# A transformer chain on one core: the end of the first mixing stage reordered, and the 512-column product of W_high with both parts of h in all four feed-forward stages

### Which function is being tuned?

```python
def _swiglu(x, w_gate, w_up, w_down):
    return (jax.nn.silu(x @ w_gate) * (x @ w_up)) @ w_down

# first_block
f = _swiglu(_rmsnorm(x, ffn1_pre_g), ffn1_w_gate, ffn1_w_up, ffn1_w_down)    # stage 0
x = x + 0.5 * _rmsnorm(f, ffn1_post_g)
h = _rmsnorm(x, mix_pre_g)
...                                                       # two kinds of attention, 8 heads each
x = x + _rmsnorm(heads @ w_out, mix_post_g)               # end of the first mixing stage
f = _swiglu(_rmsnorm(x, ffn2_pre_g), ffn2_w_gate, ffn2_w_up, ffn2_w_down)    # stage 1
x = x + 0.5 * _rmsnorm(f, ffn2_post_g)
# second_block, layer 0 and 1: a mixer, then
x = x + swiglu(rms_norm(x, ffn_norm[layer]), w_gate, w_up, w_down)           # stages 2 and 3
```

### Which lines change?

`BOTH` now names items 2 to 20 in each stage; before it was 2 to 8 and 14 to 20 in stage 0, 14 to 20 in stage 1, 10 to 20 in stage 2 and 2 to 20 in stage 3. The up product is no longer multiplied by the row factor: it stays in the product up to the down sum, and is applied there, row by row, in `post_ffn`, `gained` and `plain_x`. At the end of the first mixing stage TensorE's units, ScalarE's and VectorE's splits and squares come in another order, the split of the first feed-forward item is cut into halves, and filler products stand between the transposes of x.

```diff
-BOTH = (((2, 8), (14, 20)), ((14, 20),), ((10, 20),), ((2, 20),))
+BOTH = (((2, 20),),) * 4
...
             wait_unit(pe, 0, 8)
             out_unit(0, 0, 0, range(4), pair_out)
+            pe.wait_ge(s["ropT_evac"], 7)
+            out_unit(0, 0, 1, range(4), pair_out)
             pair_transposes(7)
             pair_values(6)
-            pe.wait_ge(s["ropT_evac"], 7)
-            out_unit(0, 0, 1, range(4), pair_out)
+            for t in range(TT):
+                out_unit(0, 1, t, (4, 5), pair_out)
             pair_values(7)
-            for ks in ((4, 5), (6,), (7,)):
+            for k in (6, 7):
                 for t in range(TT):
-                    out_unit(0, 1, t, ks, pair_out)
+                    out_unit(0, 1, t, (k,), pair_out)
...
             transposes(2, 0, 0)
             transposes(2, 0, 1)
+            fill(6, 0)
             transposes(2, 1, 0)
+            fill(3, 0)
             ffn(1, 2, lambda: transposes(2, 1, 1))
...
+            def gu_high_half(g, w):
+                wait_used(act, g - 2)
+                act.wait_ge(gu_loaded[g % 2], loaded(g))
+                ws = slice(w * 1024, w * 1024 + 1024)
+                nc.scalar.activation(gu[0][:, g % 2, ws], gu_raw[:, g % 2, ws], ACT.Copy) \
+                  .then_inc(s["half_high" if w == 0 else "gu_high"], 1)
... post_ffn
-                                         ACT.Square, accum_out=st["pss"][:, t:t + 1]).then_inc(s["psq_done"], 1)
+                                         ACT.Square, scale=st["rinv"][:, t:t + 1],
+                                         accum_out=st["pss"][:, t:t + 1]).then_inc(s["psq_done"], 1)
... ScalarE, end of the mixing stage
             pair_pT_out(7)
+            out_high(0, 0)
             pair_high(6)
             pair_high(7)
-            out_high(0, 0)
             out_high(0, 1)
             warm_sqrt()
             post_mix_square(0)
-            out_high(0, 2)
             post_mix_square(2)
+            gu_high_half(FFN_ITEM[1], 0)
+            gu_high_half(FFN_ITEM[1], 1)
             post_mix_square(1)
... VectorE, a feed-forward item
-                    if not both:
-                        nc.vector.tensor_tensor(prod_s[:, h, :], rB[:, :], up[:, 0:SEQ], ALU.mult) \
-                          .then_inc(s["up_scaled"], 1)
-                    else:
+                    up_sum = up[:, 0:SEQ]
+                    if both:
+                        up_sum = prod_s[:, h, :]
                         dve.wait_ge(s["up_rest"], nth)
-                        nc.vector.tensor_tensor(prod_s[:, h, :], up[:, 0:SEQ], prod_s[:, h, :], ALU.add) \
-                          .then_inc(s["up_sum"], 1)
+                        nc.vector.tensor_tensor(up_sum, up[:, 0:SEQ], up_sum, ALU.add).then_inc(s["up_sum"], 1)
                         dve.wait_ge(s["up_sum"], nth)
-                        nc.vector.tensor_tensor(prod_s[:, h, :], prod_s[:, h, :], rB[:, :], ALU.mult) \
-                          .then_inc(s["up_scaled"], 1)
                     dve.wait_ge(s["silu_ready"], plain(G0 + 1))
-                    dve.wait_ge(s["up_scaled"], plain(G0 + 1))
-                    nc.vector.tensor_tensor(prod_s[:, h, :], sil_s[:, h, :], prod_s[:, h, :],
+                    nc.vector.tensor_tensor(prod_s[:, h, :], sil_s[:, h, :], up_sum,
... gained, after a feed-forward stage (plain_x alike, with x added)
+                    i = nc.vector.scalar_tensor_tensor(postw[:, t, hs], bank(k), st["rinv"][:, t:t + 1],
+                                                       gpost[:, p % 2, hs], ALU.mult, ALU.mult)
... VectorE, end of the mixing stage
             pair_low(6)
+            out_low(0, 0)
             pair_low(7)
-            out_low(0, 0)
             out_low(0, 1)
             dve.wait_ge(s["gpost_loaded"], 32)
             dve.wait_ge(s["psq_done"], 3)
             gained(1, 0)
-            out_low(0, 2)
             dve.wait_ge(s["psq_done"], 4)
             gained(1, 2)
+            dve.wait_ge(s["half_high"], 1)
+            gu_low_half(FFN_ITEM[1], 0)
+            dve.wait_ge(s["gu_high"], FFN_ITEM[1] + 1)
+            gu_low_half(FFN_ITEM[1], 1)
             dve.wait_ge(s["psq_done"], 5)
             gained(1, 1)
             row_factor(1, 0)
             normed_x(1, 0)
             normed_x(1, 1)
+            dve.wait_ge(s["psq_done"], 6)
+            gained(1, 3)
             row_factor(1, 1)
             normed_x(1, 2)
-            dve.wait_ge(s["psq_done"], 6)
-            gained(1, 3)
             normed_x(1, 3)
```

More of the change, by code:

```diff
@@ L298, in build @@
             "ident_loaded", "first_loaded", "first_high", "first_low", "filler_set",
-            "sq_done", "std_ready", "last_half", "rinv_ready", "rB_psum", "rB_ready", "hT_psum", "hT_high", "hT_low",
-            "gate_scaled", "up_scaled", "gate_sum", "up_sum", "gate_rest", "up_rest", "gelu_done", "vfree",
+            "sq_done", "std_ready", "last_half", "half_high", "rinv_ready", "rB_psum", "rB_ready", "hT_psum", "hT_high", "hT_low",
+            "gate_scaled", "gate_sum", "up_sum", "gate_rest", "up_rest", "gelu_done", "vfree",
             "gu_high", "gu_split", "dn_high", "dn_split",
@@ L1816, in gained @@
                 t, hs = half_of(k)
-                nc.vector.tensor_tensor(postw[:, t, hs], bank(k), gpost[:, p % 2, hs], ALU.mult) \
-                  .then_inc(s["gained"], 1)
+                if p % 2:
+                    i = nc.vector.tensor_tensor(postw[:, t, hs], bank(k), gpost[:, p % 2, hs], ALU.mult)
+                else:
+                    i = nc.vector.scalar_tensor_tensor(postw[:, t, hs], bank(k), st["rinv"][:, t:t + 1],
+                                                       gpost[:, p % 2, hs], ALU.mult, ALU.mult)
+                i.then_inc(s["gained"], 1)
             def row_factor(p, t):
@@ L1838, in plain_x @@
                 wait_bank(dve, p, k)
-                nc.vector.tensor_tensor(x[:, t, hs], x[:, t, hs], bank(k), ALU.add).then_inc(s["x_ready"], 1)
+                if p % 2:
+                    i = nc.vector.tensor_tensor(x[:, t, hs], x[:, t, hs], bank(k), ALU.add)
+                else:
+                    i = nc.vector.scalar_tensor_tensor(x[:, t, hs], bank(k), st["rinv"][:, t:t + 1], x[:, t, hs],
+                                                       ALU.mult, ALU.add)
+                i.then_inc(s["x_ready"], 1)
             def after_ffn(p):
```

### What does the profiler show before the change?

One profiled execution on the slowest core, in us unless ns is written; L12 is line 12 of the kernel. 1 busy time (PEld: TensorE's weight loads), 2 busy tenths in 40 slices (PEclk: granted clock), 3 DMA queues, 4 the chain that ended last, 5 costly groups with the idle time before them and its releaser, 6 DMA issues.

```text
span 1095.3 us, 19670 instructions
## 1 busy us (share of the span) xinstructions
PE 1076.9 (98%) x7532; PEld 965.7 (88%) x7532; DVE 796.7 (73%) x1117; ACT 577.0 (53%) x792; POOL 209.7 (19%) x222
## 2 busy tenths in 40 slices
PE   9999999999999999999999999999999999999997
PEld 8889989898789999888998999888999888888886
DVE  5866676886679876776775898677658558777674
ACT  6545444667666334455685643454443565544453
POOL 0006000031059996000000497000000000000000
PEclk9999999999999999999999999999999999999999
DMA  7865455342346655453344655554434235645541
GB/s 261 293 240 200 173 176 209 116 154 78 115 154 232 208 200 196 174 177 124 127 150 154 227 215 177 194 203 173 173 117 157 97 133 180 224 172 179 205 153 39
DMA packets 36520, 189.73 MB, mean 173 GB/s; under 512 B 3825, under 2 KB 4593, under 8 KB 21617
## 3 DMA queue, kind: packets, MB, share of 16 engines
q1 hardware_dynamic: 34160, 181.48, 46.4%
q10 hardware_dynamic: 2016, 6.43, 1.8%
q0 software_dynamic: 288, 1.05, 0.3%
HBM read 187.90 MB, written 1.05 MB: 173 GB/s over the span
## 4 chain that ended last, share of the span: by engine, by line
PE 90%; DVE 4%; ACT 4%; issue 1%; DMA 1%; SPq 0%; ACTq 0%; DVEq 0%
PE ps L585 21%; PE ps L539 19%; PE ps L532 16%; PE ps L618 9%; PE ps L535 8%; PE ps L720 5%; PE ps L559 2%; PE ps L640 1%; DVE gu_low L1650 1%; ACT gu_high L1077 1%; PE ps L673 1%; PE ps L968 1%; DMA gu_raw<-in_wgu 1%; PE ps L491 1%; PE ps L704 1%
## 5 line engine op out<-in xcount | busy, mean ns | idle before, releaser
L532 PE MATMUL ps<-hT,gu_high 128*128 128x512 f32 x736 | 261.8, 398 | 0.0
L539 PE MATMUL ps<-hT,gu_high 128*128 128x256 f32 x1216 | 220.7, 283 | 0.0
L535 PE MATMUL ps<-hT,gu_low 128*128 128x256 f32 x736 | 206.6, 281 | 0.0
L1779 DVE TENSOR_TENSOR gu_low<-gu_raw,gu_high 128x2048 fp32r<-128x2048 f32 x83 | 194.8, 2347 | 5.3 <-ACT gu_high L1173 5.1
L539 PEld LDWEIGHTS ps<-hT,gu_high 128*128 128x128 f32 x1216 | 191.8, 192 | 2.6
L1173 ACT ACTIVATE gu_high<-gu_raw 128x2048 fp32r<-128x2048 f32 x84 | 160.5, 1911 | 33.9 <-PE ps L539 32.6
L539 PE MATMUL ps<-hT,gu_low 128*128 128x256 f32 x608 | 172.0, 283 | 0.0
L532 PEld LDWEIGHTS ps<-hT,gu_high 128*128 128x128 f32 x736 | 138.3, 188 | 34.1 <-issue 0.3
L535 PEld LDWEIGHTS ps<-hT,gu_low 128*128 128x128 f32 x736 | 139.0, 189 | 1.8
L1149 ACT ACTIVATE ffn_s<-ffn_s 128x256 f32<-128x256 f32 x88 | 36.8, 418 | 168.3 <-DVE ffn_s L1734 113.8
L539 PEld LDWEIGHTS ps<-hT,gu_low 128*128 128x128 f32 x608 | 116.6, 192 | 0.0
(11 more groups left out here) (315 smaller groups left out, 1845.7 us busy)
## 6 DMA issues: line engine op xcount, KB each, us to landing
gu_raw<-in_wgu SPq DMA_DIRECT2D x126, 1024.0 KB, 4.8
dn_raw<-in_wdn SPq DMA_DIRECT2D x88, 512.0 KB, 5.3
x<-in_x SPq DMA_DIRECT2D x2, 512.0 KB, 5.4
gu_raw<-in_wgu SPq DMA_DIRECT2D x2, 512.0 KB, 6.0
scratch<-in_glu ACTq DMA_DIRECT2D x1, 1024.0 KB, 6.6
scratch<-in_biasM ACTq DMA_DIRECT2D x1, 1024.0 KB, 5.7
out_x<-scratch SPq DMA_DIRECT2D x4, 256.0 KB, 2.6
s5in<-in_s5in ACTq DMA_DIRECT2D x1, 768.0 KB, 4.3
```

The source lines that it names most:

```text
L532: nc.tensor.matmul(out, gu[0][:, sl, o:o + P], hT_both[:, k, :, :].rearrange("p a s -> p (a s)"), start=k == 0, stop=False)
L535: i = nc.tensor.matmul(out[:, 0:SEQ], gu[1][:, sl, o:o + P], hT[0][:, k, :], start=False, stop=k == KC - 1)
L539: i = nc.tensor.matmul(out[:, 0:SEQ], gu[pw_][:, sl, o:o + P], hT[px][:, k, :], start=(pw_, px, k) == (0, 0, 0), stop=(pw_, px, k) == (1, ...
L1779: nc.vector.tensor_tensor(gu[1][:, sl, :], gu_raw[:, sl, :], gu[0][:, sl, :], ALU.subtract).then_inc(s["gu_split"], 1)
```

### How long did it take before?

| what | before |
|---|---|
| median of 3 runs | 1096.35 us (1096.2 to 1097.5) |
| profiled execution: time, span | 1097.15 us, 1095.3 us |
| TensorE busy | 1076.9 us, 98% |
| VectorE, ScalarE, GpSimd busy | 796.7, 577.0, 209.7 us |
| chain that ended last | PE 90%, DVE 4%, ACT 4%, issue 1%, DMA 1% |
| DMA | 189.73 MB, 173 GB/s |

### What was expected?

The prediction took TensorE to set the time where the change acts. Its terms, 1096.35 - 2.6 - 1.3 - 1.0 + 0.3, gave about 1091.7 us; it forecast 1091.5 us, between 1088.5 and 1094.0.

### Faster or slower?

Change in run time: -0.2%.

The changed kernel takes 1094.21 us (median of 11 runs, 1093.77 to 1096.19), the kernel before 1096.42 us (11 runs, 1096.0 to 1097.63): a ratio of 0.998, 95% interval 0.9973 to 0.9988. It is 2.2 us faster, where 4.9 us were forecast, and it lies just outside the range of 1088.5 to 1094.0 us.

What follows compares the result with a forecast made beforehand.

Steps and rivals of the forecast that it cites:

- the room on VectorE: Feed-forward loops beside a busy GpSimd: one more VectorE operation of 0.4 us leaves over 1 us an item free.
- the clock at the start of stage 1: Start of the feed-forward stage after the first mixing stage: fillers keep TensorE at full rate, saving about 1 us.
- The moved row factor: Four post-stages: a few VectorE operations become slightly longer as the factor moves there, an allowance of 0.3 us.
- The slower outcome that I named: Stages 1 and 2: splits half a microsecond late in 20 items, TensorE waits, about 1102 us; chance of slower 0.05.
- The gain of an item: Feed-forward loops, stages 0 to 2: the wide form saves some 0.1 us an item, 2.6 us over 26 items.
- The wait ahead of the last transposes: End of the first mixing stage: the new order hides all of TensorE's 1.27 us wait for the last pair's probabilities.

### Why was the prediction wrong?

The direction was right, and so were several terms; the size was not, as the gain was 2.2 us and not 4.9. The step that failed first is the room on VectorE: in stage 1 the wide items (one 512-column product for both parts of h in place of two of 256) ran into a VectorE that GpSimd slows down. That lost 1.2 us there, and only because the row factor had been moved off the up product was it not far more: with the factor put back the kernel took 1100.74 us, a ratio of 1.0029 to the kernel before, and with the list of wide items as the sole change 1102.88 us, ratio 1.0052, slower than before. It is not the whole miss: without this loss the gain would have been some 3.4 us (2.2 + 1.2, an estimate). Most of the rest is the term of 1.0 us that I gave to the clock at the start of stage 1, which the trace of the kernel before had and, by the clocks of its executions (below), its median hardly did. My terms also add up to 1091.75 us, and I wrote 1091.5 without a reason.

- **Room on VectorE: this step failed.** I wrote that one more VectorE operation of 0.4 us leaves over 1 us an item free, from 71.90 us of work in a stretch of 91 us, and so put the loss at nothing. That is a mean over two different stretches: between 340 and 375 us VectorE was busy for 32.30 of 35 us in the kernel before. Three items of stage 1 took 9.11, 8.74 and 8.50 us in place of 8.39. With GpSimd's operations there cut to a sixteenth of their columns, which leaves out most of their values, all were back at 8.39, stage 1 was 1.2 us shorter, and the kernel took 1093.21 us, ratio 0.9962. One operation was also not all that the wide form brings: VectorE stands some 0.8 us an item waiting for ScalarE's copy of up's right half, behind the silu.
- **The moved row factor: counted only as a cost of 0.3 us, and that is the larger miss in reading.** It takes one operation an item off VectorE. The wide form adds two, the sums of the halves of gate and of up, as the wide items of the kernel before show:

```profile
442.36 0.42 DVE L1738 TENSOR_TENSOR ffn_s<-ps,ffn_s 128x256 f32<-128x256 f32 x1
...
445.19 0.42 DVE L1757 TENSOR_TENSOR ffn_s<-ps,ffn_s 128x256 f32<-128x256 f32 x1 [1.95 <-ACT ffn_s L1161]
```

So my "one operation more" was right only as a balance of two things that I had not counted, which is luck. Items of stages 1 and 2 together are 8.3 us shorter with the factor moved than with it put back. It did cost something as well: the mixing stages behind stages 0 and 1 became 0.26 and 0.27 us longer, as the run with the factor put back shows (112.60 and 104.65 us against 112.86 and 104.91).
- **The slower outcome that I named came true in the kernel with only the list changed.** I priced it at 1102 us, and 1102.88 was measured there. The mechanism is the one I named, TensorE waiting for late splits; that the price fits is luck in part, as I had half a microsecond in each of 20 items, and the loss was 5.5 us in stage 1 and 3.0 in stage 2, up to 1.6 us in single items. I put it aside as unlikely for the whole change, and that holds only with the factor moved.
- **The gain of an item: right, slightly low.** The wide item takes 8.39 us against 8.50, and 26 items give 3.0 us, where I had 2.6. Stages 0 and 2 gained 0.75 and 0.91 us as they should.
- **The wait ahead of the last transposes: right.** TensorE's wait of 1.27 us for the last pair's probabilities is gone, and the first mixing stage is 1.38 us shorter (1.64 with the row factor put back).
- **The clock at the start of stage 1: right in the trace, wrongly charged to the median.** The slow products that I meant the fillers to speed up were the granted clock at its lower level (1.2 GHz for some 3 us, after 4.5 us in which TensorE had only 12 transposes to do); the fillers keep it at 2.4 GHz there, and the start of the stage is 0.99 us shorter. Without them, in the changed kernel, the fall is back and the start takes 14.31 us. The fall is in the trace of the kernel before; with only the list of wide items changed, the same order at that place and no fillers, it is not, and the start takes 13.10 us. The rows, first of the kernel before and then of that one (granted clock third from the end):

```profile
312.00:314.00 2.00, 2.00 (x12) 2.00 (x11) 1.13 (x2) 1.18 (x1) 1.57 (x6) 0.50 0.66 252
...
312.00:314.00 2.00, 2.00 (x19) 2.00 (x19) 1.13 (x2) 1.94 (x4) 1.66 (x5) 1.00 0.76 254
```

So the fall is not in every execution. The eleven of the kernel before lie in two groups, six at 1096.00 to 1096.42 us and five at 1097.12 to 1097.63; the profiled one, at 1097.15 us with a mean granted clock of 0.996 of full speed, is of the upper group, and the median of 1096.42 is of the lower. Of the 41 further executions of this kernel beside the experiments, the 12 with a mean clock of 0.996 or less all took 1097.24 us or more, and 17 of the 19 with 0.998 or more took 1097.08 or less. Little of the 1.0 us was therefore in the median; how much exactly was not measured. As an estimate, the differences between the two traces sum to -1.9 us with 13.10 us for the start of stage 1 in the kernel before, and without the start of the kernel, which varies; the medians differ by 2.2. Fillers alone in the kernel before gained nothing (ratio 1.0008): in that order they delay the transposes by 0.94 us.
- **What I did not have:** 0.71 us at the start (22.57 to 23.28 us to the first down product in eight kernels, and 22.59 in the changed kernel without fillers, whose start is the same, so it varies from run to run), and 0.47 us after the last product. There ScalarE's first square starts 1.12 us after VectorE begins its last additions to x, and 0.78 in the kernel before. Why is open: the tail is 8.33 us with the factor put back and 8.00 with the old list, so neither part alone explains it.

The Trainium skill, page "SBUF — State Buffer", section "Who interferes with whom", says that a VectorE instruction with two SBUF inputs contends with a GpSimd instruction that reads SBUF, that the order of issue decides which of two blocks the other, and that a VectorE instruction with at most one SBUF input, outside the 2-port perf modes, does not contend. The rows of this case agree where GpSimd's operation has two operands: the low part of the activation, two SBUF inputs, took 2.58 us behind such an operation that began 0.09 us earlier, and 0.46 in the mean where it was cut, while the add with an operand in PSUM stayed at 0.41 to 0.42 us. They do not show it for GpSimd's operations with one operand in the kernel after: beside those of 256 and 1024 columns the same low part took 0.42 to 0.58 us, five times (in the kernel with GpSimd's work cut one such case took 1.22 us).

The Trainium skill, page "TensorE: Matmul & The Clock Gate", section "What's actually happening", says that the same kernel shows a different count of slow products at its start from run to run. Here the slow products stand in the middle of a kernel: of two kernels with the same instructions there, one trace had them and the other had not.

### What carries over to other kernels?

Look for the room of a second engine in the densest stretch, not in the mean of the stage: here 79% over 91 us hid 92% over 35 us. Beside a GpSimd that runs long two-operand operations, count VectorE's operations with two SBUF operands: where VectorE is the slower engine each removed one counts in full (one operation of about 0.5 us an item was worth 8.3 us over two stages, some 0.6 us in each of the 13 items that were stretched with it). Before a term of a trace is taken off a median, see whether the profiled execution lies at the median: here it lay 0.7 us above. And put fillers only where TensorE waits anyway.

### What did the runs show of the hardware?

That GpSimd delays VectorE by whole operations was new to me in this size: 0.46 us became 2.58, and 1.27 became 3.42. It hangs on GpSimd's operation, not on its busy share: in the kernel after, the low part of the activation took 0.42 to 0.43 us with no GpSimd operation under way at its start (64 times), and 0.79 to 0.93 us inside a two-operand one of 256 columns (12 times). A 512-column product saves little over two of 256: 0.11 us an item over 16 pairs, about 7 ns a pair. And nine small fillers made a mixing stage 0.94 us longer in one order of instructions and not at all in another.
